# A third of the scaling of one-hot rows moved from ScalarE to GpSimd

**Profiler page.** How to read it: one execution, slowest core, us unless ns; L and a number is a source line. 1 busy time by engine, 2 the same in 40 slices (tenths; PEclk the granted TensorE clock), 3 DMA queues, 4 the chain that set the end, 5 groups by cost and what they waited for, 6 DMA issues and landing times. The chain is left out here.

```text
span 3143.4 us, 31729 instructions
## 1 busy us (share of the span) xinstructions
PE 2513.9 (80%) x10649; PEld 1759.3 (56%) x10649; DVE 1811.6 (58%) x3538; ACT 976.6 (31%) x2413; POOL 1153.0 (37%) x1001
## 2 busy tenths in 40 slices
PE   6998998898999888999998799976001337999995
PEld 5667888776867777986676544432001235444442
DVE  5664333543212841613562779887877779555555
ACT  4532333223122532423322233332003777111111
POOL 0003233432422123000002266655666643555554
PEclk9999998999998989899658899988555558999998
DMA  3221000222322012221002699998999875999998
GB/s 124 81 68 41 14 14 16 81 82 68 107 70 91 1 41 68 82 81 55 4 1 87 244 363 360 328 354 323 349 375 367 333 287 192 405 402 396 397 398 316
DMA packets 215791, 586.63 MB, mean 187 GB/s; under 512 B 21968, under 2 KB 75632, under 8 KB 215376
## 3 DMA queue, kind: packets, MB, share of 16 engines
q0 software_dynamic: 110592, 402.70, 34.1%
q1 hardware_dynamic: 105040, 181.94, 16.7%
HBM read 582.38 MB, written 2.20 MB: 186 GB/s over the span
## 5 line engine op out<-in xcount | busy, mean ns | idle before, releaser
L2902 POOL DMA_INDIRECT expert_weights<-in_peer_u,expert_ids x384 | 371.6, 968 | 207.2 <-issue 108.1
L3187 PE MATMUL ex_lone<-expert_weights,ex_diag 128*128 128x512 f32 x512 | 246.7, 636 | 65.1 <-ACT ex_diag L3059 47.2
L2962 DVE CUSTOM_DVE_ANT_0 expert_weights<-expert_weights,ex_lone 128x1024 f32<-128x1024 f32 x244 | 282.3, 1217 | 25.2 <-issue 25.2
L3217 PE MATMUL qu_qp<-weights_raw,expert_weights 128*128 128x512 f32 x512 | 244.9, 600 | 7.4 <-DMA weights_raw<-in_peer_v 6.3
L3217 PE MATMUL qu_sp<-weights_raw,expert_weights 128*128 128x512 f32 x512 | 240.6, 592 | 0.0
L3048 ACT ACTIVATE ex_small<-expert_dots 128x1 f32<-128x1 f32 x256 | 51.1, 200 | 558.8 <-DVE expert_dots L2962 496.2
L3187 PEld LDWEIGHTS ex_lone<-expert_weights,ex_diag 128*128 128x128 f32 x512 | 102.2, 204 | 198.7 <-issue 194.8
L2902 POOL DMA_INDIRECT expert_weights<-in_peer_v,expert_ids x128 | 125.6, 981 | 138.4 <-PE ex_lone L3187 74.0
L3217 PEld LDWEIGHTS qu_qp<-weights_raw,expert_weights 128*128 128x128 f32 x512 | 92.1, 189 | 142.8 <-issue 74.9
L3217 PEld LDWEIGHTS qu_sp<-weights_raw,expert_weights 128*128 128x128 f32 x512 | 97.3, 190 | 122.5 <-issue 122.5
L2962 DVE CUSTOM_DVE_ANT_0 expert_weights<-expert_weights,ex_build 128x1024 f32<-128x1024 f32 x122 | 142.0, 1217 | 32.0 <-ACT ex_build L3112 14.2
(11 more groups left out here) (541 smaller groups left out, 6642.0 us busy)
## 6 DMA issues: line engine op xcount, KB each, us to landing
weights_raw<-in_peer_v SPq DMA_DIRECT2D x128, 512.0 KB
weights_raw<-in_a_w_in SPq DMA_DIRECT2D x24, 1024.0 KB
weights_raw<-in_b_w_in SPq DMA_DIRECT2D x16, 1024.0 KB
weights_raw<-in_w_in SPq DMA_DIRECT2D x14, 1024.0 KB
weights_raw<-in_peer_query SPq DMA_DIRECT2D x11, 1024.0 KB
weights_raw<-in_a_w_out SPq DMA_DIRECT2D x8, 1024.0 KB
weights_raw<-in_b_w_out SPq DMA_DIRECT2D x8, 1024.0 KB
expert_weights<-in_peer_u,expert_ids POOLq DMA_INDIRECT x384
```

What stands on the lines that cost most here:

```text
L2902: nc.gpsimd.indirect_dma_start(out=row, out_offset=None, in_=table, in_offset=bass.IndirectOffsetOnAxis(ap=ids[:, tile, s:s + 1], axis=0)) ...
L2962: nc.vector.tensor_tensor_reduce(u, u, row, 1.0, 0.0, ALU.mult, ALU.add, dot[:, tile % 2, s:s + 1]).then_inc(dotted, 1)
L3187: last = nc.tensor.matmul(acc[FIRST][half][:, :], diag[:, s % DIAGS, :], v_row(FIRST, s)[:, half * 512:(half + 1) * 512], start=False, sto ...
L3217: last = nc.tensor.matmul(acc[tile][half][:, :], w_t[:, k, b, :], v_block(b)[:, half * 512:(half + 1) * 512], start=False, stop=b == BLOCK ...
```

**Old kernel.**

- Time, median of 3 runs: 3034.51 us (3032.05 to 3036.07)
- Span of the profiled execution, from first to last instruction: 3143.4 us
- Mean granted TensorE clock: 0.864
- TensorE busy in the span: 2513.9 us, 80%
- VectorE busy: 1811.6 us, 58%
- ScalarE busy: 976.6 us, 31%
- GpSimd busy: 1153.0 us, 37%

**Computes.**

```python
def block(xb):                       # 128 tokens at a time
    ...                              # two top-k searches give ids, top_s
    gate = jax.nn.softmax(top_s, axis=-1).reshape(tb, PEER_HEADS * PEER_TOPK)
    u = u_emb[ids]                   # 128 rows of 1024 for each token
    act = jax.nn.gelu(jnp.einsum('ted,td->te', u, xb).astype(jnp.float32), approximate=False)
    w = (gate * act).astype(xb.dtype)
    return jnp.einsum('te,ted->td', w, v_emb[ids])
```

**Change tried.** In the second table (k = 1) GpSimd multiplies the kind-0 one-hot rows of the batches 2, 5, 8, ..., 29 by the weights, in one instruction of 128x512 elements for each batch. ScalarE scales the other 22 batches, in four instructions each as before. GpSimd's instruction stands in its program behind the u gather of tail slot 4, 5, ..., 13 and ahead of the v gather of the same slot. TensorE waits for GpSimd's own semaphore in these batches.

```diff
+POOL_EVERY = 3
+on_pool = lambda k, m: k == 1 and m % POOL_EVERY == POOL_EVERY - 1
+pool_through = lambda m: (m + 1) // POOL_EVERY
...
+    pool_scaled = sem("pool_scaled")
...
+            def scale_batch(m):
+                if m == POOL_EVERY - 1:
+                    pool.wait_ge(evacuated, first_built(1) + 1)
+                pool.wait_ge(hotted, hotted_by(m))
+                rows_of = hot(BATCHES + m, 0)
+                nc.gpsimd.tensor_tensor(rows_of, rows_of, turned[:, 2, BATCH * m:BATCH * (m + 1)].unsqueeze(2).to_broadcast([P, BATCH, P]),
+                                        ALU.mult).then_inc(pool_scaled, 1)
...
                 gather(u_row(LAST, s), u_emb, LAST, s, tail_landed[s % TAIL])
+                m = POOL_EVERY * (s - TAIL + 1) - 1
+                if 0 <= m < BATCHES:
+                    scale_batch(m)
                 if s >= TAIL:
                     wait(vector_mixed, s - TAIL + 1)
...
             for m in range(BATCHES):
-                scale_hots(1, m)
+                if not on_pool(1, m):
+                    scale_hots(1, m)
                 if m:
                     keep_batch(1, m - 1)
...
             def build_batch(k, m):
                 g, at = BATCHES * k + m, first_built(k) + 1 + m
-                pe.wait_ge(scaled, g + 1)
+                if on_pool(k, m):
+                    pe.wait_ge(pool_scaled, pool_through(m))
+                else:
+                    pe.wait_ge(scaled, g + 1 - (pool_through(m) if k else 0))
```

**Effect.** Change in run time: +1.1%.

| | before | after |
|---|---|---|
| Time, median | 3033.28 us (3029.36 to 3036.07) | 3065.8 us (3062.96 to 3067.12) |
| Span of a profiled execution | 3026.9 us (second profile) | 3061.2 us |
| Second table, from the transposes of its keys to the first dense matmul | 67.49 us | 106.94 us |
| From there to the end of the span | 487.6 us | 485.9 us |

The ratio is 1.0107, with a 95% interval of 1.0092 to 1.0121: the changed kernel is 28 to 37 us slower.

A forecast was written before the change was run, and what follows sets the result against it. It took VectorE to bound the second table's build; 29 us of waits plus 4 us at the table's end made 33 us, with half of 8 us for the clock 37 us: 3071 us, range 3055 to 3087 us.

The forecast's parts named there:

- Who sets the pace: Second table's build: VectorE, busy 64.56 of 65 us, sets the pace; taking a third of ScalarE's scaling shortens nothing ending last.
- The way to a faster kernel that it named: Second table: room free in time, rounds 0.2 us shorter, build about 2 us earlier, kernel 3032 us; faster given 0.03.
- The chain: GpSimd's queue: v gather after VectorE's mix, u gather ending 3.3 us after it, product of 1.42 us ending at 4.8 us.
- TensorE's batch: Second table: a batch costs TensorE 1.38 us, so the one GpSimd scales is built 6.2 us after the mix.
- VectorE's two batches: Second table: VectorE meanwhile makes two batches in 2.6 us, 1.29 us each; its third needs the late batch's room.
- The wait: Second table: VectorE waits 3.6 us for a room, eight times, for batches 8, 11, ..., 29: 29 us.
- the clock term: TensorE's granted clock may sink from 0.85 towards 0.50: batch 2.3 us, 0.9 us more in nine rounds, 8 us, half taken.
- The end of the table: Last batches of the second table: its end comes about 4 us later as well, for batch 29.
- Nothing gives it back: Behind the table, TensorE (busy 205.07 of 210 us) and the tail both start later by the full amount.

The follow-up runs named there:

- second profile: The kernel of before, unchanged, profiled once more because the first profile's span was 110 us above the timed runs; time 3028.64 us, span 3026.9 us, table 67.49 us.

**Why the prediction was right.**

The prediction was 3071 us, slower by 37 us; the kernel took 3065.8 us, 28 to 37 us more than before. The main cause is the place of GpSimd's product. The gathers of the tail, the last tile of tokens, go through the same queue: a v gather waits until VectorE has mixed an earlier v row into the output, a u gather stands behind it, and the product behind both. So the batch that it scales is built only 6.5 us after that mix, while VectorE runs out of rooms, the three buffers for one-hot rows, after 2.4 us. It waits 4.13 us in each of eight rounds of three batches, 33.0 us in all, in a table that took 106.94 us instead of 67.49. Moving the same products one tail slot ahead took the table to 74.75 us, and a memset of 128x1 in the product's place, with ScalarE doing all the scaling, still made it 95.01 us.

Point by point:

- **Who sets the pace.** It said that VectorE does and that relief of ScalarE shortens nothing. Right: with the ten scalings left out altogether the table took 66.59 us and the kernel 1.0004 of the time before (0.9991 to 1.0017). The way to a faster kernel that it named, a round 0.2 us shorter by that relief, is no more than the 0.9 us of table seen there.
- **The chain.** It put the product's end, with 0.1 us to hand over, 4.8 us after the mix, by the v gather (0.8 us to its start, 1.21 us long), the u gather (0.94 us) and a product of 1.42 us read from another one of the same size. Measured 4.4 us: the gathers as predicted, the product 1.05 us. This term was too large by 0.4 us.
- **TensorE's batch.** It took 1.38 us with the clock as before, and 0.9 us more should the clock fall, counted by half. In the changed kernel the batch that VectorE waits for came after 4.8 to 5.1 us of idle time of TensorE and took 2.07 to 2.08 us in every one of the eight rounds, 0.7 us over the 1.38; the next one took 1.8 to 1.9 us, and the third 1.16 us again. The granted clock over the table was 0.66, where it was 0.85 before. This term was too small by 0.2 to 0.3 us, since half of 0.9 had been counted.
- **VectorE's two batches.** It gave them 2.6 us, 1.29 us each. They took 2.4 us (from the end of the mix at 2481.57 to 2483.98 us), as one instruction pair starts 1.2 us after the one before it. The wait became 0.2 us longer by that.
- **The wait.** 3.6 us predicted without the clock term and 4.1 with half of it, eight times; measured 4.13 us, eight times, 33.0 us. That the two agree so closely is in part luck. The product was put 0.4 us too long, which made the predicted wait too long; the batch on the slower clock was put 0.2 to 0.3 us too short and VectorE's two batches 0.2 us too long, which together made it too short by about as much.
- **The end of the table.** It put 4 us on the last batches. From the last mix of a full round to the first dense matmul the changed kernel took 2575.33 - 2562.94 = 12.39 us, that of before 2539.29 - 2532.62 = 6.67 us: 5.7 us more. This term was too small, and 1.3 us of what it lacked is shown below: GpSimd's u gather took 1.99 us there instead of 0.94, and the product 1.27 instead of 1.05, beside VectorE's instructions.
- **What it did not speak of.** VectorE and GpSimd hold each other up. In the first round one pair of VectorE's instructions took 2.12 us instead of 1.29 beside GpSimd's first product. In the eight rounds that set the time VectorE was idle while the product ran, so it cost little here; with the products moved one slot ahead it is about all that is left, 7.3 us.
- **Nothing gives it back.** Right, as far as the profiles can tell: behind the table the kernel of before needs 487.6 us and the changed one 485.9 us, and that stretch spreads over 485.9 to 495.4 us in seven profiled executions. TensorE's blocks and the tail start later together.

The sum for the table was thus 37 us for a measured 39.5 us: 33 for the rounds and their clock, measured 33.5, and 4 for the end, measured 5.7; the rest is 0.3 us ahead of the first mix. For the kernel it was 37 us for a measured 32.5 us between the medians. The table's 39.5 us and the kernel's 32.5 us are not the same measurement. The two profiled executions differ by 34.3 us in span: the changed one began its table 3.4 us earlier (2468.39 against 2471.80 us) and took 1.7 us less behind it. Over the seven profiled executions other than the first one of before, whose programs ahead of the table are the same in work and order, that start lay anywhere from 2467.32 to 2473.61 us, so 3.4 us there is within the spread of single executions. The three with the longest tables began it earliest (2467.32 to 2468.96 us), though, and whether that is chance stays open.

The changed kernel's last rounds, GpSimd and VectorE side by side in the timeline:

```profile
2565.26 1.22 DVE L2977 CUSTOM_DVE_ANT_0 tk_wide<-tk_wide,xn 128x1024 f32<-128x1024 f32 x1
2565.30 1.99 POOL L2906 DMA_INDIRECT xn<-in_peer_u,expert_ids  x1 [0.30 <-issue]
...
2567.31 1.27 POOL L2922 TENSOR_TENSOR ex_hots<-ex_hots,ex_turned 128x512 f32<-128x512 f32 x1
...
2568.64 2.08 PE L3229 MATMUL ex_build<-ex_hots 128*128 128x128 f32 x8 [6.37 <-POOL ex_hots L2922]
```

In the eight rounds before this one that gather took 0.93 to 0.94 us, while VectorE mostly waited. But VectorE's being busy is not enough to stretch it. The same gather in the second profile of before ran beside the same dot product and took 0.94 us:

```profile
2534.93 0.94 POOL L2902 DMA_INDIRECT xn<-in_peer_u,expert_ids  x1 [0.31 <-issue]
2534.94 1.24 DVE L2962 CUSTOM_DVE_ANT_0 tk_wide<-tk_wide,xn 128x1024 f32<-128x1024 f32 x1
```

There the gather began 0.01 us ahead of the dot product, in the changed kernel 0.04 us behind it. With the products one slot earlier, it began 0.03 us behind (2542.06 against 2542.03 us) and took 1.99 us again.

**What to carry to other kernels.**

Before giving work to an engine with idle time, look at what stands ahead of it in that engine's queue and what that waits for: GpSimd was busy only 20 of 65 us, and yet work of 1 us put in its queue cost 4 us a round, because the first of the two gathers ahead of it waited for VectorE and the second stood behind that one. Count the rooms between the engine that makes data and the one that releases them, since a late batch is free up to their number and costs the full difference from there. And relieve only the engine that sets the pace: ten scalings off ScalarE were worth nothing here.

**What the runs showed of the hardware.**

- **GpSimd and VectorE hold each other up.** A product of 128x512 on GpSimd took 1.05 us with VectorE idle and 1.80 us beside VectorE's dot product and mix; the mix beside it took 2.05 us instead of 1.28. When the product came in the middle of VectorE's is_equal pair, the pair took 2.51 us instead of 1.28 and the product its 1.05. This fits engines that take turns by whole instructions, where the one that waits loses about what the other still takes; no run tests that reading by itself. The Trainium skill, "GPSIMD Engine Reference", section "1. Specifications", says that GpSimd's SBUF interfaces are shared with VectorE, with contention where VectorE's instruction has two inputs in SBUF; the dot product, the mix and is_equal have two, and the products agree.
- **A gather's issue can be stretched too, and the order of start seems to decide.** Begun 0.04 us behind VectorE's dot product it took 1.99 us, begun 0.01 us ahead of one it took 0.94 us. Beside the is_equal pairs of the kernel of before the gathers kept their 0.94 and 1.21 us; with the products one slot earlier a u gather beside such pairs took 1.46 us. These are readings of a few cases, and no run sets the order on purpose.
- **A bare semaphore of GpSimd passes its gathers.** With only a semaphore raised behind the two gathers, TensorE was released 1.08 us before the second gather began; with a memset of 0.11 us in the same place the release came 0.17 us after the memset began, and the memset began when that gather ended. In these runs an order of GpSimd's program was an order in time for the instruction that ran on the engine, and not for the semaphore by itself.
- **The clock is low where the wait is.** TensorE's eight matmul instructions of a batch took 2.08 us behind its idle 4.8 us, at a granted clock of 0.50 (1.2 GHz), and 1.16 us two batches later at 1.00 (2.4 GHz):

```profile
2485.99:2488.07 2.08, 2.08 (x9) 2.08 (x10) 0.00 (x0) 0.00 (x0) 0.00 (x0) 0.50 0.79 274
2489.91:2491.07 1.16, 1.16 (x8) 0.97 (x8) 1.16 (x3) 0.43 (x1) 0.00 (x0) 1.00 0.00 0
```

This goes into VectorE's wait in full: with the product ahead of the u gather the wait was 1.61 us where the batch took 2.08 us, 1.41 us in a round where it took 1.87 us, and 1.16 us in one where it took 1.63 us.
